# Key and value tiles with the mLSTM first, then B's queries and attention, in a hybrid decoder layer on eight cores

## The chip, the cores and the metric

One Trainium2 chip, all 8 cores, one launch. The metric is the device time in microseconds of the slowest core, as a median of runs. The cores don't exchange data; each computes 64 of the 512 prompt rows (and what its mixers need of the rows ahead of them) and one of eight sample rows.

## The reference

One layer of a hybrid decoder, D = 2048, 512 prompt tokens and 8 single-token samples:

```python
h = rmsnorm(x, norm1)
z = h @ w_in          # columns: au av | bq bk bv | cq ck cv co ci cf
# A: gated MLP, causal 128x128 mixing within chunks
a_out = gelu(au) * (tril(w_s) @ rmsnorm(gelu(av)) + b_s)
# B: sliding-window (128) attention, 16 query heads, 2 kv heads of 64, sinks, relative bias
q, k = rmsnorm(bq per head), rmsnorm(bk per head)
p = exp(s - mx) / (sum(exp(s - mx)) + exp(sink - mx))      # s = q k / 8 + bias
b_out = p @ bv
# C: mLSTM, 4 heads (qk 64, v 128), matrix state, gates ci, cf, then a norm per head
c_out = rmsnorm(mlstm(cq, ck, cv, ci, cf)) * sigmoid(co)
x = x + concat(a_out, b_out, c_out) @ w_out
# FFN: up-projection 2 x 5632, causal conv of width 3, silu gate, down-projection
x = x + conv_ffn(rmsnorm(x, norm2))
```

The mLSTM needs keys and values of all 512 tokens on every core; B and A need them only for the last 198 columns (`NS`), queries and the output for 70 (`NT`).

## The kernel before

The weights come in 178 units of 1 MB (128 partitions x 2048 floats): 30 of the input projection (`IN_UNITS`, in the order in which TensorE takes them), 16 of the output projection, 132 of the FFN. Each matmul is done in parts to keep fp32 precision: a unit is split in two halves, each half into an upper part `w_hi` (ScalarE, `hi_half`, L836) and the rest `low` in place (DVE, `lo_half`, L1123); TensorE multiplies upper by both parts of the activations, lower by the upper one.

There are three forms of unit in the input projection. Units `ck`, `cv` are wide tiles: 16 weight tiles against all 516 columns (318 in `h_early`, 198 in `h_side`). `bk`, `bv`, `av` and `cq` are narrow tiles over 198 or 70 columns (L509, L517). `bq`, `au`, `co` are row units (`row_unit`, L541; matmuls L533, L537): activations stationary, 512 weight columns moving, four units to a group of 70 x 512, which ScalarE copies out, TensorE turns and DVE reads back.

Raw units land in ring places: 5 in `ring`, 4 in `ring_e`, 3 in `ring_h`, 1 in `ring_o`. The last eight lie over data of the front: `ring_e` over `h_early` (free when the last wide tile is used), `ring_h` over `h_side` (free at the first `au` unit), `ring_o` at the first output unit. `EARLY_DONE`, `SIDE_DONE`, `OWN_DONE` (L291) are those moments as counts of used halves. SyncE issues one load per unit in order and waits until its place is free; `w_hi` has six places, so ScalarE may run up to three units ahead.

Nothing plans the order at run time. Every engine goes through the units u = 0 to 29 and does the small steps that hand-written tables name: TensorE unit u, with `PE_MID[u]` after its first half and `PE_STEPS[u]` after it; ScalarE the upper halves of unit u + 2, then `ACT_STEPS[u]`; DVE the lower halves of u + 2, `DVE_MID[u]`, the read of tile u out of PSUM, then `DVE_STEPS[u]`. The queues are strict: a step whose input is late holds all that stands behind it, the splits of coming units among them.

Before, the order is two key tiles, B's keys, half the queries, B's values, the rest of the queries with the two `cq`; attention's steps (`scores0/1`, `prob0/1`, `turn0/1`, `out0/1`) stand at units 11 to 18, that is among the four `cv` tiles; mLSTM's steps (`values`, `keys`, `c_scores`, `c_sums`, `c_state`, `c_sample`) stand at 19 to 23 among `av` and `au`. `softmax_arg` (L1196) takes maximum and difference on DVE, ScalarE one exponential over 66 x 1552, and `softmax_scale` (L1203) sum and product on DVE. The query norm works on turned queries: a square on ScalarE, a matmul with `inv_64`, a root, a reciprocal and a product on DVE.

Of the kernel before, what the change touches and what calls it, by code (L numbers as in the profile page):

```python
# [24 lines left out]
AX_X = mybir.AxisListType.X  # L25
# [33 lines left out]
IN_UNITS = [("ck", 0), ("ck", 1), ("bk", 0), ("bq", 0), ("bq", 1), ("bv", 0), ("bq", 2), ("bq", 3), ("cq", 0), ("bq", 4), ("bq", 5),  # L59
            ("cq", 1), ("bq", 6), ("bq", 7)] + [(kind, i) for kind in ("cv", "av", "au", "co") for i in range(4)]  # L60
U_BK, U_BV, U_CV, U_AV, U_AU, U_CO, U_OUT = 2, 5, 14, 18, 22, 26, 30
# [42 lines left out]
def hybrid_layer(nc, io):  # L104
# [125 lines left out]
    bias_s = ra.take("bias_s", [8, 2, P])  # L230

    r_av = Region(r_z_av, NS * 16)
    bq_sq = r_av.take("bq_sq", [P, 8, NT])
    r_lo = Region(r_mix.end - KC * NT * 4, KC * NT * 4)
    bq_rs = r_lo.take("bq_rs", [P, 8, NT])
# [4 lines left out]
    mx, sm, es = (sb.take(n, [QN, 8, 2]) for n in ("mx", "sm", "es"))  # L240
# [47 lines left out]

    raw_places = [(t[:, i, :], low[:, i, :]) for t, low, n in ((ring, low_ring, RAW), (ring_e, low_e, RAW_E), (ring_h, low_h, RAW_H),
                                                              (ring_o, low_o, 1)) for i in range(n)]  # L290
    EARLY_DONE, SIDE_DONE, OWN_DONE = half_no(U_AV, 0), half_no(U_AU, 0), half_no(U_OUT, 0)  # L291
# [27 lines left out]
    def done(n):  # L319

        return half_no(n, 1) + 1

# [4 lines left out]
    def group_bank(g):  # L327

        return 1 + 2 * (g % 2)
# [23 lines left out]
    def bank(u):  # L353

        return 2 * (tile_no(u) % 2)
# [21 lines left out]
    def store(eng, dst, src):  # L377
# [6 lines left out]
    PE_STEPS = {1: ["norm", "gates"], 5: ["rows_out"], 7: ["kv_norm"], 8: ["group0"], 9: ["q_norm0"], 11: ["scores0"],  # L384
                14: ["q_norm1"], 15: ["scores1"], 16: ["turn0"], 17: ["turn1", "s_turn"], 18: ["out1", "s_out"], 19: ["values"],
                20: ["keys"], 21: ["c_scores"], 22: ["c_outer", "c_sums"], 23: ["c_state", "c_sample"], 25: ["v_turn"],
                26: ["group2", "c_norm"]}
    PE_MID = {14: ["group1"], 16: ["s_scores"], 17: ["out0"]}
    ACT_STEPS = {1: ["norm", "gates", "gates_log"], 4: ["gates_exp"], 6: ["bias", "k_square"], 8: ["k_root", "group0"],
                 9: ["q_square0"], 10: ["q_root0"], 12: ["scores0"], 13: ["group1"], 14: ["q_square1"], 15: ["q_root1"],  # L390
                 16: ["scores1", "turn0"], 17: ["s_scores", "turn1"], 20: ["values", "decays"], 22: ["v_gelu", "c_sums"],
                 24: ["c_state", "c_square"], 25: ["group2", "v_square"], 26: ["c_root"], 27: ["u_gelu"], 29: ["group3"]}
    DVE_EARLY = {5: ["gate_rows"]}
    DVE_MID = {14: ["group1"], 15: ["q_norm1"], 16: ["s_scores"], 17: ["out0", "s_prob"]}
    DVE_STEPS = {1: ["gates"], 4: ["g_scale"], 5: ["rows_out"], 8: ["kv_norm"], 9: ["group0"], 10: ["q_norm0"], 11: ["scores0"],
                 12: ["prob0"], 15: ["scores1"], 16: ["turn0", "prob1"], 17: ["turn1", "s_turn"], 18: ["out1", "s_out"],
                 19: ["decay"], 20: ["keys"], 21: ["c_scores"], 22: ["c_outer"], 23: ["c_sample"],
                 24: ["a_wm"], 26: ["v_scale"]}
# [65 lines left out]
    def _(pe):  # L464
# [24 lines left out]
        def tile(u):  # L489

            if tile_no(u) >= 2:

                pe.wait_ge(s("tile_read"), tile_no(u) - 1)
            if U_CV <= u < U_CV + 2:

                pe.wait_ge(s("group_read"), u - U_CV + 1)
# [56 lines left out]
        def step(name):  # L553
            if name[:5] == "group":

                g = int(name[5])
                pe.wait_ge(s("in_tok"), g + 1)
                for i in range(4):
                    mm = pe.transpose(ps[:, group_bank(g), i * NT:(i + 1) * NT], group_tok(g)[:, i * P:(i + 1) * P],
                                      ident[0:NT, 0:NT])  # L560
                mm.then_inc(s("in_turned"), 1)
            if name == "norm":
                pe.wait_ge(s("sq_total"), 1)
                for i in range(2):
# [16 lines left out]
            if name == "rows_out":  # L581
# [3 lines left out]
                pe.wait_ge(s("g_scaled"), 1)  # L585
                for j in range(4):
                    pe.transpose(ps[:, 4, 4 * j:4 * j + 4], gates[:, 5, j * P:(j + 1) * P], ident[0:4, 0:4])

                pe.transpose(ps[0:NT, 4, 32:32 + P], rs1[:, M0:XW], ident)
                for p in range(2):  # L590
                    pe.matmul(ps[:, 4, 16 + 2 * p:18 + 2 * p], sel_pair[:, p, :], g_s[:], start=True, stop=True)
                for i in range(4):
                    pe.matmul(ps[:, 5, i * NT:(i + 1) * NT], sel[:, i, :], max_row[:], start=True, stop=True)
                    mm = pe.matmul(ps[:, 6, i * NT:(i + 1) * NT], sel[:, i, :], m_row[:], start=True, stop=True)
                mm.then_inc(s("rows_mm"), 1)
            if name == "values":
                pe.wait_ge(s("tile_read"), tile_no(U_CV) + 4)
                pe.wait_ge(s("b_read"), 3)
# [1099 lines left out]
```

## Time and profile before

| | us |
|---|---|
| median of 3 runs | 687.4 (685.19 to 688.23) |
| profiled execution | 689.74 |
| its span, slowest core (7) | 688.2 |
| spans of the other cores | 681.5 to 686.5 |
| TensorE busy | 644.1 (94%) |
| DVE busy | 569.8 (83%) |
| ScalarE busy | 476.3 (69%) |
| bytes moved per core | 196.12 MB, 285 GB/s over the span |

The busy shares are means over a front of some 235 us (input projection and mixers) and a long regular rear (output projection and FFN). An engine that is busy for 94% of the time isn't the limit in every stage; the rows further down are taken by stage and by core.

### The profile page before, as it was taken

What the parts mean: (1) busy time and instruction counts of PE and PEld (TensorE: products, weight loads), DVE (VectorE), ACT (ScalarE), POOL (GpSimd) and SP (SyncE); (2) the same over time, 40 slices, a digit from 0 to 9 for tenths busy, and PEclk for the clock granted to TensorE, in tenths of its full rate; (3) what the DMA queues carried; (4) which work ended last, traced back from release to release, by engine and by line L of the source; (5) the groups of instructions that cost most, each with busy time, mean ns of one, the idle gap of its engine ahead of it and who ended that gap; (6) DMA issues with size and microseconds to landing.
All of it is one profiled execution on the core that took longest, in us unless ns stands there. A gap on an engine that the chain in (4) does not pass through costs nothing.

```text
span 688.2 us, 10988 instructions; the slowest of 8 cores (681.5 to 688.2 us)
## 1 busy us (share of the span) xinstructions
PE 644.1 (94%) x3155; PEld 438.5 (64%) x3155; DVE 569.8 (83%) x823; ACT 476.3 (69%) x663; POOL 18.9 (3%) x54
## 2 busy tenths in 40 slices
PE   1988689999999899988999999999999999999996
PEld 1956567989996466645666666666666666666663
DVE  3887869865786798979888889888999999999987
ACT  4944254521545977788777777877888888888884
POOL 0000000000100000000000000000000000000010
PEclk9999579999999999988888888889999999999999
DMA  8954267321799999999999999999999999999991
GB/s 220 348 216 150 95 230 252 116 74 62 260 340 293 275 267 335 346 344 347 334 329 344 346 347 345 330 334 340 345 349 333 331 343 348 343 338 332 343 327 50
DMA packets 28535, 196.12 MB, mean 285 GB/s; under 512 B 3602, under 2 KB 4122, under 8 KB 5174
## 3 DMA queue, kind: packets, MB, share of 16 engines
q1 hardware_dynamic: 26580, 191.46, 82.9%
q10 hardware_dynamic: 1898, 3.96, 1.8%
q8 instruction: 28, 0.46, 0.3%
q14 instruction: 29, 0.24, 0.2%
HBM read 194.14 MB, written 1.27 MB: 284 GB/s over the span
## 4 chain that ended last, share of the span: by engine, by line
PE 77%; DVE 11%; issue 4%; ACT 4%; DMA 3%; DVEq 0%; SPq 0%; ACTq 0%
PE ps L533 41%; PE ps L537 21%; PE ps L509 4%; DVE low_ring L1123 3%; DMA x<-x 3%; PE ps L517 2%; PE ps L505 2%; ACT w_hi L836 2%; PE ps L515 1%; PE ps L798 1%; DVE low_ring_h L1123 1%; PE ps L671 1%; DVE conv L1458 1%; PE ps L626 1%; DVE rs L1215 0%
## 5 line engine op out<-in xcount | busy, mean ns | idle before, releaser
L1123 DVE TENSOR_TENSOR low_ring<-ring,w_hi 128x1024 fp32r<-128x1024 f32 x166 | 195.0, 1218 | 29.7 <-ACT w_hi L836 29.3
L836 ACT ACTIVATE w_hi<-ring 128x1024 fp32r<-128x1024 f32 x166 | 167.0, 1049 | 26.0 <-PE ps L517 16.2
L533 PE MATMUL ps<-w_hi,h_hi 128*70 128x512 f32 x352 | 144.1, 410 | 2.3 <-ACT w_hi L836 2.3
L533 PE MATMUL ps<-w_hi,h_lo 128*70 128x512 f32 x352 | 143.9, 409 | 0.0
L1123 DVE TENSOR_TENSOR low_ring_e<-ring_e,w_hi 128x1024 fp32r<-128x1024 f32 x96 | 112.5, 1218 | 17.6 <-ACT w_hi L836 17.6
L836 ACT ACTIVATE w_hi<-ring_e 128x1024 fp32r<-128x1024 f32 x96 | 95.7, 1048 | 6.3 <-PE ps L517 4.2
L1123 DVE TENSOR_TENSOR low_ring_h<-ring_h,w_hi 128x1024 fp32r<-128x1024 f32 x72 | 84.5, 1218 | 5.9 <-ACT w_hi L836 5.8
L533 PE MATMUL ps<-w_hi,gate_hi 128*70 128x512 f32 x176 | 72.6, 412 | 3.8 <-DVE gate_lo L1470 2.0
L533 PEld LDWEIGHTS ps<-w_hi,h_hi 128*70 128x70 f32 x352 | 51.9, 147 | 36.4 <-issue 3.3
L836 ACT ACTIVATE w_hi<-ring_h 128x1024 fp32r<-128x1024 f32 x72 | 72.1, 1047 | 2.1 <-PE ps L537 1.9
L533 PEld LDWEIGHTS ps<-w_hi,h_lo 128*70 128x70 f32 x352 | 51.8, 147 | 33.6 <-issue 0.4
L533 PE MATMUL ps<-w_hi,gate_lo 128*70 128x512 f32 x176 | 71.7, 407 | 0.0
L509 PE MATMUL ps<-h_side,w_hi 128*128 128x396 f32 (+1 forms) x192 | 46.2, 335 | 0.0
L537 PE MATMUL ps<-low_ring,h_hi 128*70 128x512 f32 x128 | 41.5, 407 | 0.3 <-DVE low_ring L1123 0.3
L537 PE MATMUL ps<-low_ring_e,h_hi 128*70 128x512 f32 x124 | 41.1, 415 | 0.2 <-DVE low_ring_e L1123 0.2
L1458 DVE SCALAR_TENSOR_TENSOR conv<-zp,param,conv 128x68 f32<-128x68 f32 x176 | 39.0, 283 | 2.7 <-DVE conv L1458 0.5
L1035 ACT ACTIVATE z_tok<-ps,small 70x512 f32<-70x512 f32 x22 | 15.1, 685 | 37.3 <-PE ps L537 37.3
L517 PE MATMUL ps<-h_side,low_ring 128*128 128x198 f32 (+1 forms) x192 | 33.8, 274 | 6.1 <-DVE low_ring L1123 6.0
L533 PEld LDWEIGHTS ps<-w_hi,gate_hi 128*70 128x70 f32 x176 | 25.8, 147 | 19.6 <-issue 4.7
L533 PEld LDWEIGHTS ps<-w_hi,gate_lo 128*70 128x70 f32 x176 | 25.9, 147 | 14.8
L517 PEld LDWEIGHTS ps<-h_side,low_ring 128*128 128x128 f32 x192 | 29.2, 197 | 6.7 <-issue 6.7
L509 PEld LDWEIGHTS ps<-h_side,w_hi 128*128 128x128 f32 x192 | 33.0, 190 | 0.7 <-issue 0.4
(305 smaller groups left out, 960.5 us busy)
## 6 DMA issues: line engine op xcount, KB each, us to landing
ring<-units SPq DMA_DIRECT2D x81, 1024.0 KB, 13.4
ring_e<-units SPq DMA_DIRECT2D x48, 1024.0 KB, 14.8
ring_h<-units SPq DMA_DIRECT2D x36, 1024.0 KB, 16.1
ring_o<-units SPq DMA_DIRECT2D x11, 1024.0 KB, 15.6
x<-x SPq DMA_DIRECT2D x4, 1032.0 KB, 17.5
ring<-units SPq DMA_DIRECT2D x4, 512.0 KB, 17.0
param<-param ACTq DMA_DIRECT2D x1, 1187.0 KB, 7.1
bias<-bias ACTq DMA_DIRECT2D x1, 800.2 KB
```

The costliest lines, as they stand in the source:

```text
L505: pe.matmul(ps[:, bank(u), 0:S0], w, h_early[:, k, part, :], start=(k == 0 and part == 0), stop=False, skip_group_check=True)
L509: pe.matmul(side_out(u)[:, 0:2 * (XW - a)], w, h_side[:, k, :, a - S0:NS], start=(k == 0), stop=False, skip_group_check=True)
L515: pe.matmul(ps[:, bank(u), 0:S0], w, h_early[:, k, 0, :], start=False, stop=(k == KC - 1), skip_group_check=True)
L517: mm = pe.matmul(side_out(u)[:, 0:XW - a], w, h_side[:, k, 0, a - S0:NS], start=False, stop=(k == KC - 1), skip_group_check=True)
L533: pe.matmul(to, tokens(k, part), upper[:, i * COLS:(i + 1) * COLS], start=(start and part == 0), stop=False, skip_group_check=True)
L537: mm = pe.matmul(to, tokens(k, 0), lower[:, i * COLS:(i + 1) * COLS], start=False, stop=stop, skip_group_check=True)
L626: pe.matmul(ps[:, 5, i * NT:(i + 1) * NT], v_tok[:, j, i, 0:P], decay[:, j, i, :], start=(j == 0), stop=(j == 3))
L671: pe.matmul(ps[0:QN, 4 + a, 0:2 * NK], bq[:, 4 * i + a, 0:QN], kz[:, :, 0:NK], start=True, stop=True)\
L836: nc.scalar.activation(split_at(n, half)[0], raw(n)[:, half * HALF:(half + 1) * HALF], ACT.Copy).then_inc(s("w_hi"), 1)
L1035: nc.scalar.activation(z_tok[:, g % 2, :], ps[0:NT, g % 2, :], ACT.Copy, scale=small[:, 6:7]).then_inc(s("z_tok"), 1)
L1123: tt(lower, raw(n)[:, half * HALF:(half + 1) * HALF], upper.bitcast(F32), SUB).then_inc(s("w_lo"), 1)
L1458: o = stt(out=c, in0=zp[:, g % 2, i, b, w:w + ND], scalar=taps[:, GJ * g + b, i, w:w + 1], in1=c, op0=MULT, op1=ADD)
```

## The change

1. `IN_UNITS` is reordered: two `ck`, then `cv` and `cq` in turn (units 2 to 7), `bq` 0 to 3, `bk`, `bq` 4 to 7, `bv`, then `av`, `au`, `co` as before. The step tables are rewritten with it: mLSTM's steps at units 5 to 12, attention's at 14 to 26. `EARLY_DONE` is now the end of `cv` 3 (unit 7, 16 used halves) instead of the start of `av` (unit 18, 36 halves).
2. Softmax of the prompt: DVE takes the maximum and its negative (66 x 16), ScalarE computes exp(s - mx) with `bias=neg` in eight instructions of 66 x 194 per half, each with its sum accumulated (`accum_out`); DVE only adds, inverts and multiplies. The sample's softmax stays.
3. The query norm is done on token-major rows ahead of the turn: a square of 70 x 512 on ScalarE, sums by DVE, a root of 70 x 8, reciprocal and product on DVE. The gain `g_bq` goes into the copy of the turned group. The two matmuls with `inv_64` are gone.
4. B's values are turned in their own step `v_own`; the key norm `k_norm` shares TensorE's step with `c_norm`. PSUM banks are given by tables (`TILE_BANK`, `GROUP_BANK`, `OUT_BANK`).
5. Gate rows, norm and gates move one unit later; `v_turn` moves from unit 25 to 27, `v_scale` from 26 to 29, and the split of B's result (`mix_b`) from `U_AU + 2` and `+ 3` to `U_AU + 6` and `+ 7`.

The core of the diff:

```diff
-IN_UNITS = [("ck", 0), ("ck", 1), ("bk", 0), ("bq", 0), ("bq", 1), ("bv", 0), ("bq", 2), ("bq", 3), ("cq", 0), ("bq", 4), ("bq", 5),
-            ("cq", 1), ("bq", 6), ("bq", 7)] + [(kind, i) for kind in ("cv", "av", "au", "co") for i in range(4)]
+IN_UNITS = [("ck", 0), ("ck", 1), ("cv", 0), ("cv", 1), ("cq", 0), ("cv", 2), ("cq", 1), ("cv", 3), ("bq", 0), ("bq", 1), ("bq", 2),
+            ("bq", 3), ("bk", 0), ("bq", 4), ("bq", 5), ("bq", 6), ("bq", 7), ("bv", 0)] + \
+           [(kind, i) for kind in ("av", "au", "co") for i in range(4)]
...
-    EARLY_DONE, SIDE_DONE, OWN_DONE = half_no(U_AV, 0), half_no(U_AU, 0), half_no(U_OUT, 0)
+    EARLY_DONE, SIDE_DONE, OWN_DONE = done(IN_UNITS.index(("cv", 3))), half_no(U_AU, 0), half_no(U_OUT, 0)
...
+    PE_MID = {2: ["norm"], 5: ["rows_out"], 7: ["c_scores"]}
+    PE_STEPS = {2: ["gates"], 5: ["keys"], 6: ["values0"], 8: ["values1", "c_outer"], 9: ["c_sums"], 10: ["c_state"],
+                11: ["c_sample"], 13: ["k_norm", "c_norm"], 14: ["group0"], 15: ["scores0"], 18: ["turn0", "v_own"], 19: ["group1"],
+                20: ["out0"], 21: ["scores1"], 22: ["s_scores"], 24: ["turn1", "s_turn"], 25: ["out1"], 26: ["s_out"],
+                27: ["group2", "v_turn"]}
+    ACT_STEPS = {1: ["norm"], 2: ["gates", "gates_log"], 4: ["gates_exp"], 5: ["bias", "decays"], 7: ["values0"], 8: ["values1"],
+                 10: ["c_sums"], 11: ["c_state"], 12: ["group0"], 13: ["q_root0", "k_square", "c_square"], 14: ["k_root", "c_root"],
+                 16: ["scores0"], 17: ["group1"], 18: ["q_root1"], 19: ["turn0", "v_own"], 22: ["scores1"], 23: ["s_scores"],
+                 24: ["v_gelu"], 25: ["turn1"], 26: ["group2"], 28: ["v_square", "u_gelu"], 29: ["group3"]}
+    DVE_MID = {3: ["gate_rows"], 5: ["rows_out", "decay"], 7: ["c_scores"], 16: ["scores0"], 17: ["prob0"], 19: ["turn0"],
+               22: ["scores1"]}
+    DVE_STEPS = {2: ["gates"], 4: ["g_scale"], 5: ["keys"], 7: ["v_diag"], 8: ["c_outer"], 12: ["c_sample", "q_sum0"],
+                 13: ["q_scale0"], 14: ["k_norm", "group0"], 17: ["q_sum1"], 18: ["q_scale1"], 19: ["group1"],
+                 20: ["c_norm", "out0"], 23: ["prob1", "s_scores"], 24: ["s_prob"], 25: ["turn1", "s_turn"], 26: ["out1"],
+                 27: ["s_out", "a_wm"], 29: ["v_scale"]}
...
             if name in ("scores0", "scores1"):
                 i = int(name[-1])
                 act.wait_ge(s("prob_arg"), i + 1)
-                nc.scalar.activation(sx[:, 4 * i:4 * i + 4, :, :], sx[:, 4 * i:4 * i + 4, :, :], ACT.Exp)
+                for a in range(4 * i, 4 * i + 4):
+                    for v in range(2):
+                        nc.scalar.activation(sx[:, a, v, :], sx[:, a, v, :], ACT.Exp, bias=neg[:, a, v:v + 1],
+                                             accum_out=sm[:, a, v:v + 1])
...
-            if u == U_AU + 2:
+            if u == U_AU + 6:
                 upper_mixed("mix_b", slice(4, 12))
...
+        def exp_arg(sc, sk, m, n, e):
+
+            link(nc.vector.tensor_reduce(out=m, in_=sc, axis=AX_X, op=MAX))
+            link(tt(m, m, sk, MAX))
+            tt(e, sk, m, SUB)
+            ts(n, m, -1.0, None, MULT).then_inc(s("prob_arg"), 1)
...
+            if name in ("q_sum0", "q_sum1"):
+                i = int(name[-1])
+                dve.wait_ge(s("in_tok"), i + 1)
+                nc.vector.tensor_reduce(out=q_ms[:, i, :], in_=q_sq[:], axis=AX_X, op=ADD).then_inc(s("q_summed"), 1)
```

## Rows read from the trace of the kernel before

**Rows 1.** Spans and mean granted TensorE clocks of cores, whole execution.

```profile
core 4: 686.5 us, clock 0.983
core 7: 688.2 us, clock 0.934
```

**Rows 2.** Core 4 in stretches: length, busy PE, PEld, DVE, ACT, POOL; PEclk, DMA, GB/s.

```profile
320.00:480.00 160.00, 160.00 (x722) 97.45 (x721) 150.22 (x213) 135.39 (x187) 7.26 (x18) 1.00 1.00 339
480.00:640.00 160.00, 147.53 (x652) 86.34 (x651) 136.69 (x185) 125.73 (x171) 13.18 (x18) 1.00 1.00 339
```

**Rows 3.** Waits of core 4 from 320 to 680 us: total, times, longest.

```profile
ACT w_hi L836 <- DMA ring<-units: 14.9, 20, 1.6
```

**Rows 4.** Core 7 in stretches, columns as in Rows 2.

```profile
120.00:170.00 50.00, 48.95 (x327) 46.36 (x326) 35.47 (x55) 17.30 (x25) 0.00 (x0) 1.00 0.25 89
...
320.00:400.00 80.00, 80.00 (x317) 48.88 (x316) 66.77 (x95) 61.80 (x87) 1.57 (x8) 0.81 1.00 339
```

**Rows 5.** SyncE's timeline, core 7: start, duration, loads issued.

```profile
173.24 3.48 SPq L438 DMA_DIRECT2D ring_e<-units  x4
```

**Rows 6.** TensorE's timeline, core 7, where the output units begin.

```profile
235.40 0.40 PE L533 MATMUL ps<-w_hi,mix_hi 128*70 128x512 f32 x1
```

**Rows 7.** TensorE's timeline, core 7, 36 to 130 us: start, duration, operation, idle before.

```profile
51.50 1.73 PE L509 MATMUL ps<-h_side,w_hi 128*128 128x396 f32 x8
...
56.29 1.09 PE L533 MATMUL ps<-w_hi,h_side 128*70 128x512 f32 x4
...
75.03 2.00 PE L517 MATMUL ps<-h_side,low_ring 128*128 128x198 f32 x8 [5.99 <-DVE low_ring L1123]
...
114.74 1.10 PE L533 MATMUL ps<-w_hi,h_side 128*70 128x512 f32 x4
...
117.52 0.46 PE L505 MATMUL ps<-h_early,w_hi 128*128 128x318 f32 x2
...
123.40 0.42 PE L559 MATMUL ps<-first,z_bq 70*128 70x70 f32 x4
```

**Rows 8.** Core 7, the stretch behind the longest hole, columns as in Rows 2.

```profile
82.70:88.00 5.30, 5.30 (x14) 2.99 (x14) 4.51 (x8) 1.43 (x2) 0.00 (x0) 0.50 0.30 83
```

**Rows 9.** DVE's timeline, core 7: `c_sample` first and last row, a `v_scale` product.

```profile
214.28 0.17 DVE L1117 COPY num<-ps 128x4 f32<-128x4 f32 x1 [1.34 <-PE ps L645]
...
217.74 0.45 DVE L1307 TENSOR_TENSOR num<-num,den 128x280 f32<-128x280 f32 x1
...
231.54 0.69 DVE L1386 TENSOR_TENSOR vn_tok<-ps,av_ms 70x512 f32<-70x512 f32 x1
```

**Rows 10.** DVE's timeline, core 7: scores, maximum, difference and product of `scores0`, `prob0`.

```profile
111.62 1.97 DVE L1337 SCALAR_TENSOR_TENSOR sx<-ps,bias 66x388 f32<-66x388 f32 x4
113.69 1.77 DVE L1198 TENSOR_REDUCE mx<-sx 66x8 f32<-66x1552 f32 x1
...
115.91 1.77 DVE L1201 TENSOR_TENSOR sx<-sx,mx 66x1552 f32<-66x1552 f32 x1
...
123.19 1.77 DVE L1208 TENSOR_TENSOR sx<-sx,sm 66x1552 f32<-66x1552 f32 x1
```

**Rows 11.** ScalarE's timeline, core 7: table load and exponential of `scores0`.

```profile
117.76 1.28 ACT L958 ACT_TABLE_LOAD   x1 [7.12 <-DVE sx L1201]
119.05 1.51 ACT L958 ACTIVATE sx<-sx 66x1552 f32<-66x1552 f32 x1
```

**Rows 12.** ScalarE's timeline, core 7: `v_square` (first, second, root) and `u_gelu`.

```profile
221.65 0.26 ACT L983 ACTIVATE av_junk<-ps 128x128 f32<-128x128 f32 x1
...
222.09 0.28 ACT L983 ACTIVATE av_junk<-ps 128x128 f32<-128x128 f32 x1
...
226.58 0.48 ACT L986 ACTIVATE av_ms<-av_ms,first 128x4 f32<-128x4 f32 x2
...
232.55 0.40 ACT L989 ACTIVATE au<-ps 128x280 f32<-128x280 f32 x1
```

**Rows 13.** The page's costliest groups: DVE's lower halves: busy, mean ns, idle before.

```profile
L1123 DVE TENSOR_TENSOR low_ring<-ring,w_hi 128x1024 fp32r<-128x1024 f32 x166 | 195.0, 1218 | 29.7 <-ACT w_hi L836 29.3
```

More of the change, by code:

```diff
@@ L239, in hybrid_layer @@
     s8 = r_wg.take("s8", [8, 2, P])
-    mx, sm, es = (sb.take(n, [QN, 8, 2]) for n in ("mx", "sm", "es"))
+    mx, neg, sm, es = (sb.take(n, [QN, 8, 2]) for n in ("mx", "neg", "sm", "es"))
+    q_ms = sb.take("q_ms", [NT, 2, 8])
     mx8, sm8, es8 = (sb.take(n, [8, 2]) for n in ("mx8", "sm8", "es8"))
@@ L379, in store @@
         eng.dma_start(dst, src).then_inc(s("stored"), 16)
[L384 to L398, printed above, removed]
+    PE_MID = {2: ["norm"], 5: ["rows_out"], 7: ["c_scores"]}
@@ L595, in step @@
+                    mm = pe.matmul(ps[:, 7, i * NT:(i + 1) * NT], sel[:, i, :], m_row[:], start=True, stop=True)
                 mm.then_inc(s("rows_mm"), 1)
-            if name == "values":
-                pe.wait_ge(s("tile_read"), tile_no(U_CV) + 4)
-                pe.wait_ge(s("b_read"), 3)
-                for i in range(4):
+            if name in ("values0", "values1"):
+                n = int(name[-1])
+                if n:
+                    pe.wait_ge(s("v_tok"), 2)
+                else:
+                    pe.wait_ge(s("kw_made"), 1)
+                pe.wait_ge(s("tile_read"), read_no("cv", 2 * n + 1))
+                for i in range(2):
@@ L903, in step @@
                 nc.scalar.activation(w_t[:], w_t[:], ACT.Exp).then_inc(s("decays"), 1)
-            if name == "values":
-                for i in range(4):
+            if name in ("values0", "values1"):
+                n = int(name[-1])
+                for i in range(2 * n, 2 * n + 2):
                     act.wait_ge(s("v_turned"), i + 1)
-                    nc.scalar.activation(v_tok[:, :, i, 0:P], ps[:, 4 + i, :].rearrange("p (j e) -> p j e", j=4), ACT.Copy)\
+                    nc.scalar.activation(v_tok[:, :, i, 0:P], ps[:, 6 + i % 2, :].rearrange("p (j e) -> p j e", j=4), ACT.Copy)\
                         .then_inc(s("v_tok"), 1)
@@ L1307, in step @@
                 tt(num[:], num[:], den[:], MULT).then_inc(s("ch_made"), 1)
-            if name == "kv_norm":
+            if name == "k_norm":
                 dve.wait_ge(s("k_rooted"), 1)
@@ L1403, in _ @@
         for u in range(U_OUT):
-            lo_half(u + 2, 0)
-            for name in DVE_EARLY.get(u + 2, ()):
-                step(name)
-            lo_half(u + 2, 1)
+            lo(u + 2)
             for name in DVE_MID.get(u, ()):
                 step(name)
-            if u == 0:
+            if u == 1:
                 step("norm")
-            read(u)
+                read(0)
+                read(1)
+            if u > 1:
+                read(u)
             for name in DVE_STEPS.get(u, ()):
                 step(name)
-            if u == U_AU + 3:
+            if u == U_AU + 7:
                 split_mixed(1, slice(4, 12))
         lo(U_OUT + 2)
-        step("c_norm")
         dve.wait_ge(s("co_sig"), 1)
```

182 lines of the change are left out of this document (98 added, 84 removed).

## The prediction

> **What bounds the kernel now.** I read four views in this order. First the spans and clocks of the cores [rows 1]: core 7 ends last at 688.2 us with a mean clock of 0.934, core 4 at 686.5 with 0.983. Then the stretches of core 4 [rows 2]: from 320 to 480 us TensorE runs without a hole, 722 matmuls in 160 us at full clock, but from 480 to 640 it gets only 652 of the same matmuls done, still at full clock, while the transfer engines are busy all the time at 339 GB/s. The waits of that core say what for: ScalarE, which makes the upper half of every weight unit, waits for a unit to land [rows 3]. A unit is 1.05 MB, so 339 GB/s is one per 3.09 us, against 2.78 us that TensorE needs for one. So this core, and with it cores 0 to 5, ends the kernel transfer bound. The 70 missing matmuls are 15.5 us, and with some 2 us after 640 its TensorE alone would end near 669.
>
> Core 7 is another case. From 320 us on its granted clock was 0.81 [rows 4] and it did 317 matmuls in 80 us instead of 361. That costs it 18 us over the stretch to about 479 us, it never starves, and it ends at 688.2. Without that stretch it too would end near 670. Three cases thus meet: TensorE alone some 670, transfers 686.5, TensorE held to 0.81 688.
>
> Where do transfers lose their time? From 120 to 170 us, at a share of 0.25 [rows 4]: five ring places are full and nobody frees one. At 173.24 us the four places of `ring_e` open [rows 5], since `EARLY_DONE` is the last value tile, and from then on the transfers are saturated.
>
> The front is TensorE's own queue: output units begin at 235.4 us [rows 6], and in the 194 us from 41 us on the timeline shows twelve holes, 17.3 us together. The largest, 5.99 us at 69 us, is DVE's gate rows standing before a split [rows 7]. After it 13 us of work ran at a granted clock of 0.50, the 1.2 GHz level [rows 8]; with a second such piece of 4.5 us at 97 us half of it is lost, 8.7 us. The work itself is then 194.4 - 17.3 - 8.7 = 168.4 us.
>
> **The units' prices** [rows 7]. A key or value tile over all tokens takes twice 5.88 us (117.52 to 123.40), a narrow tile 4.8 (51.50 to 56.29), a row unit 2.78 (114.74 to 117.52). In the kernel before, most of B's attention stands behind the four value tiles, 11.8 us each. The change puts these first and leaves attention among row units of 2.78 and narrow tiles of 4.8. This exchange of cover is the heart of the case.
>
> **Part 1: value tiles first.** The gate chain gets cover. Walking the new queue from 41 us with the rows' durations: first value tile with the norm and gate steps to 61.2, `g_rows` at 77.6, `g_scaled` at 83.0, TensorE there at 82.6. The holes of 5.99, 2.3, 2.3 and 1.6 us vanish; 0.9 and 0.5 remain. The last value tile ends at 110.8, and `ring_e` opens there instead of at 173. The mLSTM steps (c_outer, c_sums, c_state) have their inputs each time, and TensorE ends unit 13 at 139.1.
>
> **Part 2: the key norm behind `c_sample`.** On DVE, `c_sample` waits for the read of the key tile (136.3 + 1.1), then takes 3.9 us (214.28 to the end of the last product at 218.19 [rows 9]), then `q_sum0` 0.65, and on ScalarE the query root with its table load 1.5 and the key square 0.4 stand ahead: k_norm starts at 143.95. Hole 4.85 us. Behind it in TensorE's queue are all B steps.
>
> **Part 3: softmax.** Before, DVE took 2.0 us for scores, 1.77 for the maximum, 1.77 for the subtraction, then 1.77 for the sum and 1.77 for the product [rows 10]; ScalarE 1.28 for the table and 1.51 for one exponential [rows 11]. The change drops the subtraction and the sum on DVE, 3.4 us net, and makes the exponential eight instructions with an accumulator. I find no such row; the nearest is square plus accumulator read, 0.44 us from one to the next at 128 columns [rows 12], so 8 x 0.45 = 3.6 us, bounded by 1.5 (one instruction's elements) and 4.2. Net about 1.3 us shorter per half. But cover shrinks more. First half: scores on TensorE end 153.2; DVE finishes its split at 155.4, the argument at 159.8, ScalarE the sums at 165.0. Only then does ScalarE make the halves of unit 19, DVE's split of it stands ahead of the product, and `prob` comes at 170.7. TensorE has bq7, bv, av0 (12.4 us) and is through at 165.5: hole 5.2. Second half: scores end 190.9; TensorE has three row units and meets `s_scores` at 193.6, which needs the scores read at 196.1: hole 2.5. Then turn1 waits for `prob` and the sample's scores from 202.2 to 210.3: 8.1. The sample softmax follows in the same queue (ScalarE's exponential, both halves of unit 26, DVE's split, then the scaling), so s_turn waits from 211.2 to 216.9: 5.7. out1 0.5.
>
> The Trainium skill (ScalarE: Activation LUTs, What ACT_TABLE_LOAD costs) gives 1.28 us for the load and 1.38 for a drain, 2.66 per switch. The trace has the exponential 1.29 us after the load's start [rows 11]. By the page the chains would be some 1.4 us longer each, 4 us in all.
>
> **Part 4: B's result and the A group at the end.** `mix_b` comes only at 227.4. On ScalarE its upper half stands behind `v_square` and `u_gelu`, from v_turn's end at 229.0 to 236.1 (before: 221.65 to 226.97 and 1.7 for the gelu [rows 12]), on DVE the lower half behind the split of unit 31 and `v_scale` (two products like the last of [rows 9] and two reciprocals, 1.8 us): 242.7. TensorE is through at 234.6: hole 8.1. The first output unit needs exactly this.
>
> **Part 5: query norm on token rows.** TensorE loses two small matmuls (0.9 us), DVE two reciprocals and gains shorter ones; what hides it is DVE's idle time, except the 0.65 counted in part 2. Its price without cover is below 1 us. The splits themselves (1.218 us each on DVE [rows 13]) are as many as before.
>
> **The sum.** Holes from 41 us: 0.9 + 0.5 + 4.85 + 0.4 + 5.2 + 2.5 + 8.1 + 5.7 + 0.5 + 8.1 = 36.7, against 17.3: +19.4. Work -0.9. Clock: four holes or groups are 4.85 us or longer. Before, one hole of 5.99 lost 6.5 us and small ones 1.5 to 2.6. I take 2.7 each, 10.8, because row units follow and not tiny matmuls, against 8.7: +2.1 (bounds -3 and +17). Output units begin 20.6 us later, at 256.
>
> The Trainium skill (TensorE: Matmul & The Clock Gate, HAM oscillation) says that bursts of matmuls parted by waits fall to the lower clock again and again, so each wait costs twice. That speaks against this change; the trace agrees, 0.50 after the 5.99 us hole [rows 8].
>
> On the other side, 13 places are full when output begins, 43 units loaded at 256 instead of some 37 at 235, and 135 units x 3.09 = 417 us bring the last one to 673. Before, 141 x 3.09 = 436 brought it to 671. So the transfer bound stays near its 686.5 and now lies behind TensorE's. TensorE alone: 670 + 20.6 = 690.6, and 3 us for places where the two still meet: 693.6. The profiled execution was 689.74 us at a span of 688.2, so 1.5 outside it, and the median shown is 2.3 below: 693.6 + 1.5 - 2.3 = 693.
>
> **Rivals.**
> (A) A core is held to 0.81 again for as long, as core 7 in [rows 4]. That core has nothing to gain from earlier transfers: 688.2 + 20.6 + 1.5 - 2.3 = 708, or 700 if the clock losses don't come. For it: two of eight cores show it. Against: six don't. Chance 0.25.
> (B) Faster: the early release decides. If the holes come out under half of what I have, say the exponentials near their lower bound and the chains 3 us shorter each, output begins at or before 240, and the four places in hand from 110.8 us on give 4 x 3.09 = 12.4 us on the transfer-bound cores: 687.4 - 12 + 5 = 680. It decides when output begins before 245. For it: the share of 0.25 that it fills. Against: the chains are serial through three engines. Chance 0.18.
> (C) A wash: holes as counted, no more low clock than before and less work lost, output at 248 to 252, which earlier transfers just pay for: 685 to 690. Chance 0.22.
> My forecast 0.35 (its own range 690 to 699).
>
> **Range and chances.** 681 to 708: the upper end is A's value, the lower lies 1 us above B's, so that B is in only in part. Within 0.5% (684 to 690.8, about what a measurement of this kernel tells from no change) is C: 0.22. Faster is B: 0.18. Slower is mine and A: 0.60.
>
> **What the profile after would show.** `ring_e` first issued near 111 us, and transfer share over 120 to 170 us well above 0.25. No hole near 69 us. TensorE waiting at k_norm (about 5 us), at turn0 (5), turn1 (8), s_turn (6) and before the first output unit (8), with 0.50 behind them. First output unit at 250 to 258 us. Cores at full clock without starving from 480 to 640 us. The forecast is wrong if output begins before 245, if DVE or ScalarE reach those steps earlier than my walk, or if the clock rows around the holes stay at 1.00.

## The result and the profile after

The changed kernel took 693.5 us in the median of 4 runs (691.5 to 694.0), the kernel before 687.1 on the same chip: ratio 1.0083, 95% interval 1.0060 to 1.0107. The change makes the kernel 0.8% slower, a small effect that the interval keeps clear of 1. The profiled execution took 693.98 us. Executions in which one die ran more than 1% longer than the other at a lower clock are left out of every ratio here.

The spans of the cores, with their granted clocks:

```profile
core 2: 687.2 us, clock 0.973
...
core 4: 692.4 us, clock 0.970
...
core 7: 688.0 us, clock 0.973
```

No core was held to 0.81 as core 7 was in [rows 4]. So core 4 of both traces is compared: 686.5 us before, 692.4 after.

The holes of TensorE on core 4, from its timeline (start, duration, operation; in brackets the idle time before it and who ended it):

```profile
59.41 1.03 PE L596 MATMUL ps<-gate_part,first 128*36 128x258 f32 x4 [0.87 <-ACT gate_part L904]
...
82.38 0.38 PE L606 MATMUL ps<-first,gates 4*128 4x4 f32 x4 [0.62 <-DVE g_s L1293]
...
145.88 1.00 PE L673 MATMUL ps<-kv_rs,first 128*128 128x198 f32 x2 [5.50 <-ACT kv_rs L948]
...
172.72 0.25 PE L705 MATMUL ps<-first,sx 66*128 66x66 f32 x1 [3.02 <-DVE sx L1240]
...
198.40 0.59 PE L697 MATMUL ps<-param,bq 128*8 128x256 f32 x2 [0.84 <-DVE sx L1375]
...
211.87 0.34 PE L705 MATMUL ps<-first,sx 66*128 66x66 f32 x1 [7.17 <-DVE s L1388]
...
218.59 0.35 PE L722 MATMUL ps<-first,s 8*128 8x8 f32 x2 [4.72 <-DVE s L1228]
...
246.13 0.67 PE L543 MATMUL ps<-w_hi,mix_hi 128*70 128x512 f32 x1 [8.32 <-DVE mix_lo L1439]
```

In order: gates, `rows_out`, `k_norm`, the first turn, the sample's scores, the second turn, the sample's turn, and the first output unit. They are 31.1 us together. The 5.99 us hole of [rows 7] is gone. The output units begin at 246.1 us instead of 235.4 [rows 6].

The transfers have changed places too. SyncE's timeline of core 4 (start, duration, loads issued), first where the early places open, then around the first output unit:

```profile
112.35 3.44 SPq L448 DMA_DIRECT2D ring_e<-units  x4
```

```profile
238.37 0.33 SPq L448 DMA_DIRECT2D ring_o<-units  x1
250.75 0.33 SPq L448 DMA_DIRECT2D ring<-units  x1
253.79 8.51 SPq L448 DMA_DIRECT2D ring_h<-units  x3
```

`ring_e` opens at 112 instead of 173 us [rows 5]. But between 238.37 and 250.75 SyncE issues no load: every place is taken, and none comes free before TensorE has used a unit. The stretches of core 4, columns as in [rows 2]:

```profile
120.00:170.00 50.00, 44.20 (x255) 33.87 (x254) 33.84 (x46) 26.13 (x48) 0.00 (x0) 0.93 0.89 280
170.00:200.00 30.00, 26.37 (x153) 22.16 (x154) 28.20 (x48) 12.67 (x20) 0.00 (x0) 0.94 0.49 174
240.00:260.00 20.00, 13.87 (x69) 9.46 (x70) 12.43 (x21) 11.81 (x16) 0.00 (x0) 0.83 0.64 226
246.00:254.00 8.00, 7.87 (x33) 4.94 (x33) 2.85 (x4) 2.99 (x4) 0.00 (x0) 0.77 0.22 77
260.00:320.00 60.00, 57.64 (x258) 34.60 (x257) 51.02 (x62) 45.27 (x57) 0.81 (x2) 0.97 0.99 325
320.00:480.00 160.00, 157.25 (x707) 95.26 (x706) 150.80 (x208) 137.46 (x191) 6.61 (x18) 1.00 0.99 338
480.00:640.00 160.00, 154.32 (x692) 92.23 (x691) 143.81 (x198) 130.89 (x180) 10.91 (x18) 1.00 1.00 339
```

The DMA share of 120 to 170 us rose to 0.89 from the 0.25 that core 7 shows in [rows 4]. It is 0.49 behind that, and 0.64 around the first output unit. From 246 to 254 us the transfer engines nearly stand still, at a share of 0.22. In the kernel before, in the same 8 us, they run on:

```profile
246.00:254.00 8.00, 7.30 (x33) 4.21 (x32) 7.26 (x13) 5.51 (x8) 0.00 (x0) 1.00 1.02 323
```

From 320 us on TensorE does 1399 matmuls in 320 us, fewer than the 2 x 722 of a full queue, at full clock with the transfers at 339 GB/s: this kernel too ends transfer bound. The waits on loads that stood behind this (total us, times, longest), of core 4 from 320 to 680 us, answer to [rows 3] and come to 14.4 us:

```profile
ACT w_hi L855 <- DMA ring<-units: 8.4, 10, 1.7
ACT w_hi L855 <- DMA ring_e<-units: 6.0, 7, 1.2
```

What had been moved by 320 us decides. Both kernels, core 4, one stretch from 0 to 320 us, the kernel before first:

```profile
0.00:320.00 320.00, 279.49 (x1617) 217.08 (x1618) 246.22 (x369) 184.57 (x262) 5.55 (x14) 0.96 0.74 239
```

```profile
0.00:320.00 320.00, 269.71 (x1568) 212.88 (x1569) 226.89 (x357) 177.87 (x274) 4.85 (x12) 0.94 0.72 234
```

239 and 234 GB/s over 320 us are 76.5 and 74.9 MB. The missing 1.6 MB take 4.7 us at 339 GB/s; core 4 ends 5.9 us later. At 246 us the changed kernel was still 1.0 MB ahead (215 against 211 GB/s from the start). So 2.6 MB, 7.7 us of transfer, are lost from 246 to 320 us, where TensorE uses its first output units late and in part at the lower clock. (The rates are whole numbers, so each of these differences may be off by some 0.3 MB or 1 us.)

### The profile page after: what moved, and what is told of

Its sections match the earlier page's. It is cut to its first block, busy times and chain, and to the rows that moved or that the text cites. A ratio compares the mean times of both kernels' runs of the same rounds, so it can differ in the third digit from the quotient of the medians.

```text
span 692.4 us, 11006 instructions; the slowest of 8 cores (687.2 to 692.4 us)
## 1 busy us (share of the span) xinstructions
PE 625.9 (90%) x3151; PEld 425.9 (62%) x3151; DVE 563.1 (81%) x823; ACT 481.0 (69%) x693; POOL 26.0 (4%) x54
## 4 chain that ended last, share of the span: by engine, by line
PE 66%; DMA 11%; DVE 11%; ACT 6%; issue 4%; SPq 1%; DVEq 0%; ACTq 0%; POOL 0%; POOLq 0%
PE ps L543 33%; PE ps L547 17%; DMA ring<-units 5%; DMA ring_e<-units 5%; PE ps L519 3%; ACT w_hi L855 2%; DVE low_ring L1142 2%; PE ps L527 2%; PE ps L487 2%; PE ps L515 2%; DMA first<-first 1%; DVE low_ring_e L1142 1%; DVE conv L1495 1%; SPq L448 1%; PE ps L489 1%
## 5 line engine op out<-in xcount | busy, mean ns | idle before, releaser
L1142 DVE TENSOR_TENSOR low_ring<-ring,w_hi 128x1024 fp32r<-128x1024 f32 x156 | 183.7, 1220 | 28.9 <-ACT w_hi L855 28.7
L855 ACT ACTIVATE w_hi<-ring 128x1024 fp32r<-128x1024 f32 x156 | 157.0, 1049 | 41.1 <-PE ps L527 19.1
L1142 DVE TENSOR_TENSOR low_ring_e<-ring_e,w_hi 128x1024 fp32r<-128x1024 f32 x106 | 124.5, 1220 | 22.9 <-ACT w_hi L855 22.6
L543 PE MATMUL ps<-w_hi,h_hi 128*70 128x512 f32 x352 | 139.0, 395 | 2.3 <-ACT w_hi L855 2.3
L543 PE MATMUL ps<-w_hi,h_lo 128*70 128x512 f32 x352 | 138.8, 394 | 0.0
L855 ACT ACTIVATE w_hi<-ring_e 128x1024 fp32r<-128x1024 f32 x106 | 106.2, 1048 | 21.3 <-PE ps L527 8.1
L543 PEld LDWEIGHTS ps<-w_hi,h_hi 128*70 128x70 f32 x352 | 49.1, 140 | 35.0 <-issue 3.4
L547 PE MATMUL ps<-low_ring_e,h_hi 128*70 128x512 f32 x116 | 36.8, 399 | 1.6 <-DVE low_ring_e L1142 1.6
L1124 POOL COPY zp<-param 128x8 f32<-128x8 f32 x22 | 16.4, 747 | 533.5 <-ACT zp L1063 533.5
L543 PE MATMUL ps<-w_hi,mix_hi 128*70 128x512 f32 x64 | 26.0, 407 | 8.3 <-DVE mix_lo L1439 8.3
```

The lines of the kernel that those rows point to most:

```text
L543: pe.matmul(to, tokens(k, part), upper[:, i * COLS:(i + 1) * COLS], start=(start and part == 0), stop=False, skip_group_check=True)
L547: mm = pe.matmul(to, tokens(k, 0), lower[:, i * COLS:(i + 1) * COLS], start=False, stop=stop, skip_group_check=True)
L855: nc.scalar.activation(split_at(n, half)[0], raw(n)[:, half * HALF:(half + 1) * HALF], ACT.Copy).then_inc(s("w_hi"), 1)
L1124: nc.gpsimd.tensor_copy(z[:, :, :, QN:QN + 2], conv_state[:, GJ * g:GJ * g + GJ, :, :].rearrange("p b i w -> p i b w"))\
L1142: tt(lower, raw(n)[:, half * HALF:(half + 1) * HALF], upper.bitcast(F32), SUB).then_inc(s("w_lo"), 1)
```

## The experiments

Ratios are to the kernel before on the same chip. The chips differ. In two groups of runs the kernel before took 687.1 and 687.6 us, in the three others 695.8, 696.5 and 696.7. So times are compared through ratios, and a difference of ratios is turned into us at 696. As the common mark of the front I take the first matmul of the value mix (`a_wm`; L721 in the kernel before, L739 or L740 in the others), which stands behind the first two output units' matmuls; its median over the eight cores is 252.8 us in the changed kernel and 241.2 before.

**a2_after**, no edit.

> The changed kernel once more, unaltered, on the same chip as the three kernels of this group, so that they can be held against it. If the ratio to the kernel before belongs to the change and not to the chip, it is 1.008 again (1.006 to 1.010).

Ratio 1.0040 (1.0026 to 1.0054), 698.6 us; mark 253.9. The ratio lies outside the 1.006 to 1.010 that was expected. The sign holds, the size is 2.8 us here against 5.7 on the first chip, so a part of it belongs to the chip. What follows is held against this run. e1 to e3 ran on another chip, one of like time (696.7 and 695.8 for the kernel before), so their distance to it may be off by more than the intervals; the marks and holes are what they rest on. The three ran on one chip and can be held against each other: medians of 693.3 us (e1), 699.5 (e2) and 702.9 (e3), and e2 differs from the changed kernel by the release alone.

**e1_mixb_first.** ScalarE's half of the edit (VectorE's likewise, one unit earlier):

```diff
             hi(u + 2)
+            if u == U_AU + 6:
+                upper_mixed("mix_b", slice(4, 12))
             for name in ACT_STEPS.get(u, ()):
                 step(name)
-            if u == U_AU + 6:
-                upper_mixed("mix_b", slice(4, 12))
```

> The changed kernel with the split of the second mixer's last input halves (ScalarE's and VectorE's part) put ahead of v_square and u_gelu, so that the 8.3 us hole at the first output unit of core 4 goes, and v_scale comes later. Theory 1 (transfers set the end, and they stand still while every weight place is full): the output units begin some 8 us earlier, the transfers gain only the share of that stretch in which they stood still, about half, so 4 us: 689.5 us (688.5 to 691). Rival 2 (TensorE's own queue sets the end): the whole 8 us come back, 685.5. Rival 3 (the hole costs nothing, transfers are behind anyway): 693, and core 4 starves 8 us more further on.

Ratio 0.9959 (0.9942 to 0.9976): 5.6 us less than a2_after, from another chip. The 8.3 us hole is gone. Core 4's TensorE timeline goes straight into the first output unit, and only 1.9 us of a later wait is new:

```profile
235.07 0.39 PE L543 MATMUL ps<-w_hi,mix_hi 128*70 128x512 f32 x1
...
239.90 0.45 PE L576 MATMUL ps<-first,z_tok 70*128 70x70 f32 x4 [1.89 <-ACT z_tok L898]
```

The mark is at 246.4, 7.5 us earlier. Theory 1 had said that half comes back; against a2_after three quarters did, and against e2 on its own chip 6.2 us, so the run lies between theory 1 and its rival of the whole 8 us. This one swap of an order already makes the changed order faster than the kernel before.

**e2_late_release.** Edit:

```diff
-    EARLY_DONE, ... = done(IN_UNITS.index(("cv", 3))), ...
+    EARLY_DONE, ... = half_no(U_AV, 0), ...
```

> The changed kernel, but the four early output places are given to the ring where the kernel before gives them, at the start of unit 18, and not behind the last value tile. Theory 1: the four transfers then run in 172 to 200 us, where the changed kernel's transfers stand still for half of the time; the lead is lost there anyway, 693 us (692 to 695). Rival 2 (the early release is what holds the changed kernel near the kernel before): four units of about 1.2 MB at 339 GB/s are 14 us of transfer, up to 14 us more, 700 or above.

Ratio 1.0051 (1.0034 to 1.0068), mark 253.4: 0.8 us from a2_after, within the intervals. (A unit is 1.05 MB, so the four are 12.4 us of transfer, not the 14 of the expectation. The rival's 7 us or more over the changed kernel are excluded.) Core 4 shows where the four loads go:

```profile
120.00:170.00 50.00, 42.62 (x242) 32.36 (x240) 33.20 (x47) 27.18 (x48) 2.08 (x1) 0.93 0.76 210
170.00:200.00 30.00, 27.97 (x160) 23.16 (x161) 27.20 (x48) 12.06 (x20) 0.00 (x0) 0.94 0.95 314
```

In 170 to 200 us the share is 0.95, where the early release leaves 0.49. By 246 us core 4 has moved data at 217 GB/s from the start, a2_after's at 214: until the output begins the places are filled either way. In this order the early release buys nothing.

**e3_old_softmax.** Edit: one exponential for a half in place of eight with a sum, and the old `softmax_arg` and `softmax_scale` on VectorE.

```diff
-                for a in range(4 * i, 4 * i + 4):
-                    for v in range(2):
-                        nc.scalar.activation(sx[:, a, v, :], sx[:, a, v, :], ACT.Exp, bias=neg[:, a, v:v + 1],
-                                             accum_out=sm[:, a, v:v + 1])
+                nc.scalar.activation(sx[:, 4 * i:4 * i + 4, :, :], sx[:, 4 * i:4 * i + 4, :, :], ACT.Exp)
```

> The changed kernel with the softmax as before: one exponential over all sums of a half, with the subtraction (1.77 us) and the sum of a row (about 1.8 us) on VectorE, for both halves. Theory 1 (VectorE is the engine on which the chain of the attention hangs): each half's chain grows by 3.5 - 2.1 = 1.4 us, and 7 us more of work stand in front of the last mixed half, so the output units begin 3 to 7 us later, and the end is 1.5 to 4 us later: 695.5 us. Rival (the edit only moves work that is covered): 693.5, within 1 us. Rival (the eight small exponentials cost more than they free): 691.5.

Ratio 1.0099 (1.0077 to 1.0122), 4.1 us more than a2_after and 3.4 more than e2; mark 256.8, 2.9 later. Against the changed kernel's trace the holes of both turns grow by 1.3, where 1.4 was worked out. Core 4:

```profile
173.10 0.25 PE L705 MATMUL ps<-first,sx 66*128 66x66 f32 x1 [4.35 <-DVE sx L1225]
```

```profile
213.42 0.34 PE L705 MATMUL ps<-first,sx 66*128 66x66 f32 x1 [8.52 <-DVE s L1385]
```

So the softmax edit is a gain inside this change, of 0.5 to 0.6%.

**e4_before_softmax.** Edit: the kernel before with the eight exponentials, `neg`, `exp_arg` and `exp_scale` of the change.

> The kernel before with only the softmax of the change (eight exponentials with their sums on ScalarE, no subtraction and no sum on VectorE). Theory 1 (transfers set the end in the kernel before): the holes of its first and second turn shrink by 1 to 3 us together and the end stays, 687 us (686 to 688). Rival (TensorE's queue sets the end): 684.5 to 686. Rival (the exponentials cost more on ScalarE than they free): 688.5 or above.

Ratio 0.9967 (0.9937 to 0.9997), 2.3 us less; mark 239.3, 1.8 earlier (across two chips, between which the changed kernel's mark moved by 1.1). Theory 1 had the end unmoved, the first rival a gain of 1 to 2.6 us. The interval almost touches 1, so between them this run leans to the rival but does not settle it.

**e5_after_light** and **e6_before_light.** The same edit of `split_unit` in both:

```diff
-                    for part in range(2):
+                    for part in range(1 if n >= U_OUT + 20 else 2):
```

> The changed kernel, and from the 21st output unit on the matmuls with the lower part of the activations are left out (half of TensorE's work of those units, so part of the output is not computed); every weight is still loaded. Theory 1 (transfers set the end of both kernels, and the changed one's are some 6 us behind at the end): this kernel gains only the little by which TensorE's work lies behind the last landing, 2 to 4 us, and stays 4 to 7 us above the kernel before treated in the same way; about 690 us where the kernel before takes 687. Rival (in the changed kernel TensorE's own queue sets the end, and the transfers of both end alike): it falls to within 1.5 us of the kernel before treated in the same way.

> The kernel before with the same half of the matmuls left out from the 21st output unit on (part of the output is not computed), all weights loaded. Theory 1 (transfers set its end): 683 to 686 us where the kernel before takes 687, since only the work behind the last landing shrinks. Rival (its TensorE sets a good part of the end, mostly where a core waits): 680 or less.

The matmuls with the lower part of the activations are left out, and with them a part of the output. The expectations call this half of TensorE's work. The loop over the lower weights has one part already, so it is one pass of three that falls away. Ratios 1.0031 (1.0015 to 1.0048) and 0.9970 (0.9948 to 0.9992): with a third of the rear's matmuls gone, the changed kernel gains 0.1% and the kernel before 0.3%. This is what shows the transfers as the bound of the rear in both: TensorE's queue cannot set the end of a kernel that hardly notices this. Between the two there stay 4.2 us (theory 1 had 4 to 7, the rival at most 1.5). Core 4 of e5_after_light:

```profile
320.00:480.00 160.00, 134.59 (x481) 69.89 (x481) 150.02 (x208) 135.11 (x190) 34.36 (x18) 0.84 1.00 335
480.00:640.00 160.00, 122.09 (x459) 54.59 (x460) 142.34 (x197) 127.13 (x177) 25.46 (x18) 0.98 1.00 336
```

TensorE is idle for 63 of 320 us here, the DMA share is 1.00. VectorE is busy for 150 of the first 160 us, here as in the changed kernel, so it isn't far from a bound of its own; that it isn't the one is read from the DMA share and ScalarE's waits for landings, and no run takes work off it in the rear.

**e7_pipelined.** The steps of three tables planned anew (TensorE's shown), `v_turn` in banks 0 and 2, `vn_tok` in the C keys' place, `mix_b` at the end of unit 29, `c_norm` of VectorE behind the lower half of the third output unit.

```diff
-                11: ["c_sample"], 13: ["k_norm", "c_norm"], 14: ["group0"], 15: ["scores0"], 18: ["turn0", "v_own"], 19: ["group1"],
-                20: ["out0"], 21: ["scores1"], 22: ["s_scores"], 24: ["turn1", "s_turn"], 25: ["out1"], 26: ["s_out"],
-                27: ["group2", "v_turn"]}
+                11: ["c_sample"], 13: ["k_norm"], 14: ["c_norm"], 15: ["group0"], 16: ["scores0"], 18: ["v_own"],
+                20: ["turn0", "group1"], 21: ["out0"], 22: ["scores1"], 23: ["v_turn"], 25: ["s_scores"],
+                27: ["turn1", "group2"], 28: ["s_turn", "out1"], 29: ["s_out"]}
```

> The changed kernel with the steps of the attention, of the C norm and of the second mixer planned anew, so that each step of TensorE comes one or two input units later than the VectorE or ScalarE step that it needs, with v_turn in two other banks of PSUM and the value norm ahead of the last input halves. Theory 1 (the end follows the transfers, which stand still while TensorE waits with all places full): the holes fall from 31 to 8 or 12 us, the output units begin at 225 to 232 us in place of 246, and about half of that comes back at the end, where transfers set it: 683 to 687 us where the changed kernel takes 693. Rival (TensorE's queue sets the end): all of it comes back, 675 to 679. Rival (the order is bound by VectorE, of which some 84 us lie between 140 us and the output): output units begin at 238 or later and the time stays above 689.

Ratio 0.9794 (0.9774 to 0.9814), 681.9 us, on a2_after's chip: 17.1 us less. Mark 235.2, 18.7 earlier. TensorE's holes left on core 4 behind 200 us:

```profile
204.87 0.65 PE L547 MATMUL ps<-low_ring,h_own 128*70 128x512 f32 x2 [1.06 <-DVE low_ring L1142]
...
213.17 0.34 PE L705 MATMUL ps<-first,sx 66*128 66x66 f32 x1 [6.27 <-DVE sx L1240]
...
221.43 0.68 PE L715 MATMUL ps<-p_t,vz 128*128 128x264 f32 x2 [0.85 <-DVE p_t L1136]
...
228.82 0.42 PE L543 MATMUL ps<-w_hi,mix_hi 128*70 128x512 f32 x1 [2.25 <-ACT w_hi L855]
```

The expectations are on the scale of the first chip, where the changed kernel takes 693; 17.1 us less is 676, the rival's 675 to 679 and not theory 1's 683 to 687. And yet the rival's reason, that TensorE's queue sets the end, is excluded for the changed kernel by e5, and e7's own rear is short of matmuls with the transfers busy all the time:

```profile
480.00:640.00 160.00, 150.03 (x667) 89.02 (x666) 138.31 (x193) 126.65 (x175) 10.43 (x18) 1.00 1.00 334
```

The exchange rate of theory 1 was wrong: while all places are full, each load waits for a release by TensorE, so the loads shift with TensorE by the whole amount, whatever share of the time they stand still. The bytes agree. By 320 us core 4 has moved 80.3 MB (251 GB/s), a2_after's 73.6 (230 GB/s), and 6.7 MB are 20 us at 336 GB/s.

**e8_pipelined_late.** e7 with the edit of e2.

> The re-planned kernel (e7) with the four early output places given to the ring at the start of unit 18 and not behind the last value tile: the same edit that moved the changed kernel by less than 1 us. Theory 1 (the release is worth only what of its four transfers does not fit into stretches in which the transfers stand still anyway; from 120 to 260 us e7 has some 17 us of these, the four transfers are 12.5 us): within 2 us of e7, 682 to 684 where the kernel before takes 696. Rival (with TensorE no longer waiting, the release decides): 5 to 12 us more, 687 or above.

Ratio 0.9860 (0.9826 to 0.9895); but on this chip two to four cores at a time ran at a mean clock of 0.94 in most runs of e8 and e9. The cores at full clock stand at 674 to 684 us of span, e7's at 673 to 682. The rival's 5 us or more are not there, but some 2 us seem to be: the medians of these cores are 680.2 us in e8 and 677.8 in e7, the marks 237.5 and 235.2. And e9, which ran on e8's chip with the early release and the same steps up to unit 22, starts the matmuls of the first `av` unit at 169.5 to 171.3 us on the four cores 2 to 5, e8 at 172.2 to 173.8 on the four at full clock. So with TensorE no longer waiting the release has a small price, as theory 1 (within 2 us) allows.

**e9_exp_first.** Edit on e7 (tables shortened):

```diff
-        ACT_STEPS  22: ["v_gelu"], 23: ["v_square"], 25: ["scores1"], ... 27: ["turn1"]
+        ACT_STEPS  22: ["v_gelu"], 24: ["scores1"], ... 27: ["turn1", "v_square"]
-        DVE_MID    26: ["prob1"]          DVE_STEPS  24: ["v_scale"], 28: ["s_turn", "out1"]
+        DVE_MID    25: ["prob1"]          DVE_STEPS  28: ["s_turn", "v_scale", "out1"]
```

> The re-planned kernel (e7) with ScalarE's exponentials of the second half ahead of the square of the value norm (which goes behind the second turn), and the scaling of the second half one unit earlier on VectorE. On e7's core 0 the argument lay ready at 194.9 us and the exponentials began at 201.8, behind 5.6 us of the value norm and two units' upper halves; TensorE waited 6.3 us for it at 212.7. Theory 1: turn1 begins some 4 us earlier, the output units too (224 in place of 228), and the whole of it comes back at the end, where the transfers follow one for one: 678 us where e7 takes 682. Rival (the waits move to s_turn or to weights not yet split): output at 227 or later, and within 1 us of e7.

Ratio 0.9871 (0.9849 to 0.9893), with a pair or two of cores at the lower clock in every run. The rival is right. Core 2:

```profile
206.13 0.25 PE L705 MATMUL ps<-first,sx 66*128 66x66 f32 x1 [1.68 <-DVE s L1388]
...
220.83 1.22 PE L715 MATMUL ps<-p_t,vz 128*128 128x264 f32 x2 [7.16 <-DVE p_t L1136]
```

The second turn came 6 to 7 us earlier, and where e7 has 0.85 us before the attention's sum there is now a hole of 7.16. The mark is 236.9, 1.7 later than in e7. Cores at full clock span 675 to 682 us. The pair at the lower clock shows the price of that: core 7 of the profiled run had 0.79 from 260 to 320 us and 680 matmuls in 320 to 480 us, and ended at 686.2, where core 2 had 722 and ended at 678.2:

```profile
260.00:320.00 60.00, 57.80 (x232) 34.87 (x231) 47.90 (x60) 43.35 (x59) 0.42 (x2) 0.79 0.97 320
```

**e10_norm_last** and **e11_pipelined_again** (e7 without an edit). Edit of e10 on e9:

```diff
-        ACT_STEPS  27: ["turn1", "v_square"], 28: ["u_gelu"]
+        ACT_STEPS  27: ["turn1"], 28: ["u_gelu", "v_square"]
-        DVE_STEPS  28: ["s_turn", "v_scale", "out1"], 29: ["s_out", "a_wm"]
+        DVE_STEPS  28: ["s_turn", "out1"], 29: ["a_wm", "v_scale", "s_out"]
```

> e9 with the square of the value norm (some 5.3 us on ScalarE) not ahead of the upper halves of the last input unit but behind them and the gelu, and its scaling on VectorE ahead of B's last copy. e9's second turn came at 206.1 us as meant, but its last split of VectorE waited for ScalarE's halves behind this square, and TensorE then waited 7.2 us at 220.8 for the copies behind that split. Theory 1: that hole shrinks to about 2 us, output units begin at 226 or 227 where e7 has 228 and e9 231, and the cores at full clock end 2 to 4 us before e9's (678 to 680 of span): 675 to 677 of span. Rival (TensorE's own queue and the transfers now share the end, an earlier start is worth less than half): spans within 1 us of e7's.

> The re-planned kernel e7 once more, unaltered, on the same chip as e10. Cores at full clock at 676 to 680 us of span as before; a ratio of 0.979 to the kernel before if no pair of cores is held to a lower clock on this chip, 0.985 if one pair is.

Ratios 0.9807 (0.9786 to 0.9828) and 0.9821 (0.9799 to 0.9842), medians 674.3 and 675.8 us where the kernel before took 687.6; marks 234.3 and 235.3. The hole of 7.2 is 2 to 3 us now, but on the eight cores there are 3.1 to 6.1 us of wait for the upper half of the first output unit, where e7 has 2.25. The rival holds: 1.5 us from e7 in the medians and under 1 us in the spans, not told apart by the intervals. e11's ratio lies between its two cases though no core was held; its spans, 669 to 674 us, are below the expected 676 to 680, which were another chip's. e7 and e10 beat both kernels, by about 2%.

## Why the prediction came out as it did

The time was foretold as 693 and became 693.5, by luck: two errors cancel (TensorE's own end 690.6 for some 682, the transfers' 686.5 for 692.4), and the wrong one of the two was said to set the end. Step by step:

- **The gate chain and the key norm.** As said: the hole of 5.99 is gone, 0.87 and 0.62 remain (said 0.9 and 0.5), `k_norm` waits 5.50 (4.85).
- **The exponentials.** As estimated: eight with their sum take 3.6 us, one every 0.44. ScalarE's timeline of core 4:

```profile
161.88 1.28 ACT L977 ACT_TABLE_LOAD   x1 [5.77 <-DVE neg L1235]
163.18 0.46 ACT L977 ACTIVATE sx<-sx,neg 66x194 f32<-66x194 f32 x1
...
166.28 0.44 ACT L977 ACTIVATE sx<-sx,neg 66x194 f32<-66x194 f32 x1
```

The exponential begins 1.30 us after its table load starts, so the drain of 1.38 us that the Trainium skill adds (ScalarE: Activation LUTs, What ACT_TABLE_LOAD costs) does not show behind the load, and the sum without it was the right one.
- **The holes of the attention.** This term was mis-sized: 36.7 us foretold, 31.1 measured. First turn 3.0 for 5.2, the sample's scores 0.8 for 2.5, second turn 7.2 for 8.1, `s_turn` 4.7 for 5.7, `scores0` and `out1` none for 0.4 and 0.5. The last one, 8.3, was said as 8.1. The chains of VectorE and ScalarE were not the error: from the key norm's start to the first turn's 26.8 us passed (26.75 in the walk), from there to the sample's scores 25.7 (25.4). It was TensorE's own work between these points, 23.8 us for 21.6 and 24.8 for 22.9, of which the lower clock took 2.4 and 1.7. The walk has this work at full clock, and the sum then adds the lost clock to the holes in full; in the trace slow work behind one wait fills part of the next. The walk itself had the first output unit at 242.7, nearer to the measured 246.1 than the sum's 256.
- **The clock.** Nearly as sized, but counted twice in part, as just said. Core 4's busy time times what the granted clock lacks of 1.00, summed over stretches of 2 us from 40 to 252 us, is 10.4 us after (10.8 foretold) and 9.5 before (8.7 taken). Of the 10.4 only 8.6 lie ahead of the first output unit. The rows around the two middle holes:

```profile
144.00:150.80 6.80, 4.92 (x12) 3.21 (x13) 6.19 (x7) 4.86 (x9) 0.00 (x0) 0.51 1.00 227
...
210.50:222.50 12.00, 5.91 (x27) 4.19 (x28) 8.91 (x19) 7.80 (x13) 0.00 (x0) 0.51 0.64 212
```

0.51 is the 1.2 GHz level, to which the granted clock fell during each long wait or right behind it. The Trainium skill (TensorE: Matmul & The Clock Gate, HAM oscillation) says that bursts of matmuls parted by waits fall to the lower clock again and again, and the trace agrees.
- **The start of the output units.** 256 foretold, 246.1 measured. Idle time grew by 12.6 us (18.5 before, 31.1 after), not 19.4, and busy time fell by 1.9 where +1.2 was said. On three of the eight cores output began before the 245 us that the prediction names as a sign of being wrong (244.3, 244.5 and 244.7). From 320 us on, 45 of the 2 x 722 matmuls of a full queue are missing, which is 10 us; TensorE alone would thus have ended near 682, not 690.6.
- **The transfers, the step that failed.** The prediction had them run on at 3.09 us a unit from 256 us, kept their bound near 686.5 and put it behind TensorE's. By e5 it is the other way round: they set the end, at 692.4 us of span. That cores would not starve from 480 to 640 us failed with it: core 4 did 692 matmuls of 722. The lead at the first output unit was 4.9 MB, 4.7 units (52.9 MB at 246.1 against 48.0 at 235.4), near the 6 foretold. What was left out is that full places stop the loads: none was issued for 12.4 us around the first output unit, and the DMA share was 0.22 from 246 to 254 us. A lead that has filled every place cannot grow, and it is spent while TensorE waits. The mark came 11.6 us later than before and the time grew by some 6: the kernel before had no such standstill. So the reading is that the lead paid the first part of the delay and only the rest reached the end.
- **Rivals.** A did not occur in the run that counts, though it exists: e9's held pair ended 8 us later, not 20. B asked that output begin before 245 and that the release decide. e2 shows that the release decides nothing in this order, but the other half of B is right in its way: with the holes filled (e7) the order is 2% faster than before. C put the output at 248 to 252 and had earlier transfers pay for it; output came at 246.1 and they did not.

## What to carry to other kernels

When loads stand still because every place is full, ask which engine frees the next place, and when. From there a delay of that engine moves all later loads by about its whole length, even though the rear is bound by transfers and the engine idles there: in e1 the mark moved by 7.5 us and the time by 5.6, in e3 by 2.9 and 4.1, in e7 by 18.7 and 17.1. And a place that opens earlier is worth only what the places can't make up by the next point where they are all full.

In an order written by hand, place each step of the consuming queue one unit behind the step that feeds it on the other engines, and read the whole chain again after each move: e9 took 7 us out of one hole and found them in the next.

## What the runs showed of the hardware that was not expected

- The chips differ. Where the kernel before took 687 us, core 4 moved 339 GB/s; on the chips where it took 696, the kernels moved 332 to 338 in the same stretches. The 1.3% in time is more than this rate explains (0.9%), and the rest is open. It was not tested why the change costs 0.8% on one chip and 0.4% on another.
- Leaving out a third of the matmuls of the rear lowered the granted clock from 1.00 to 0.84 in 320 to 480 us, where TensorE now stood idle for 25 of 160 us. The time hardly moved.
- On one chip, pairs of cores had a mean clock of 0.94 in most runs of e8 and e9, which leave few waits. Whether the fewer waits bring it on can't be said: the profiled runs of e7 and e11, the same kernel on two other chips, had 0.98 on all cores.
